# MLP in two passes: up projection as seven block products, squared relu through DRAM, then a down pass over blocks of 512 features

## The edit

The up projection becomes a pass of its own: 32 chunks (16 groups of 256 features, two halves of the tokens), each with seven block products over pairs of token tiles, pairs of feature blocks and two halves of the contraction. A product has 4 contraction blocks in 3 parts, 12 matmuls, of 288 columns (two tiles of one side and 32 sample columns). The squared relu is written to `hid_d` in DRAM for the prompt tokens; the sample rows' down products are made meanwhile, 6 matmuls for each 128 features. The second pass reads `hid_d` and `w_down` again in 8 blocks of 512 features. A block has 7 products for 4 pairs of token tiles, each with 2 contraction blocks in 3 parts, 6 matmuls of 512 columns, accumulated in PSUM. The raw blocks are single buffered, the split parts lie in 6 slots. GpSimd forms the differences of the weights, VectorE those of the hidden values. The residual waits in DRAM (`h2_d`) and is added in later. The tokens' seven inputs for the up products are formed in the lead-in, and turned by 28 groups of 4 transposes and 2 for the sample rows, where 18 groups stood before.

```diff
+XC = 2 * P + 32
+KINDS = ("p1", "p5", "p6", "p2", "p7", "p4", "p3")
+RANK = {kind: r for r, kind in enumerate(KINDS)}
+CHUNKS = 2 * NG
...
+def up_numbers():
+    out = {}
+    for m in range(CHUNKS + 1):
+        here = [("p1", m), ("p5", m), ("p4", m - 1), ("p6", m), ("p3", m - 1), ("p2", m), ("p7", m)]
+        for what in here:
+            if 0 <= what[1] < CHUNKS:
+                out[what] = len(out)
+    return out
...
+ND = NG // 2
+DOWN = ("p1", "p5", "p6", "p3", "p7", "p2", "p4")
+NSLOT = 6
+TAIL = ("p3", "p2", "p7", "p4")
+DOWN_STEPS = [(n, kind, pair) for n in range(ND) for kind in (DOWN if n < ND - 1 else DOWN[:3]) for pair in range(4)]
+DOWN_STEPS += [(ND - 1, kind, pair) for pair in range(4) for kind in TAIL]
+PD_NO = {step: i for i, step in enumerate(DOWN_STEPS)}
...
+TILE_HALF = {"p1": (0, 0), "p2": (0, 0), "p4": (1, 0), "p5": (1, 1), "p7": (1, 1), "p6": (0, 1), "p3": (0, 1)}
+DOWN_PARTS = {"p1": (0, None, 1), "p5": (4, 0, None), "p6": (1, 1, None), "p3": (3, 2, None), "p7": (5, None, 2),
+              "p2": (2, None, 0), "p4": (6, None, 3)}
...
+        h2_d = dram("h2_d", [TOK, D])
+        hid_d = dram("hid_d", [ND, P, 4, 4, 256])
...
+        part_at = (24576, 28672, 16384, 20480, 32768, 40960, 45056)
+        wp_hi = [over(f"wp_hi{r}", at, [P, 4, P], F32R) for r, at in enumerate(part_at)]
+        wp_lo = [over(f"wp_lo{r}", at + 2048, [P, 4, P], F32R) for r, at in enumerate(part_at)]
+        up_raw = [over(f"up_raw{n}", 8192 * n, [P, KD, UC]) for n in range(2)]
...
+        wq = over("wq", 110560, [P, 2, 7, 512])
+        hq = over("hq", 139232, [P, 2, 2, 4, 256])
+        hsum = over("hsum", 155616, [P, 3, 4, 256])
...
+        slot_at = ((0, 4096, 8192, 12288), (16384, 20480, 24576, 28672), (32768, 36864, 40960, 45056),
+                   (191456, 195552, 199648, 203744), (175072, 179168, 183264, 187360), (49152, 53248, 57344, 207840))
+        dw_hi = [over(f"dw_hi{n}", at[0], [P, 2, 512], F32R) for n, at in enumerate(slot_at)]
+        dw_lo = [over(f"dw_lo{n}", at[1], [P, 2, 512], F32R) for n, at in enumerate(slot_at)]
+        da_hi = [over(f"da_hi{n}", at[2], [P, 2, 2, 256], F32R) for n, at in enumerate(slot_at)]
+        da_lo = [over(f"da_lo{n}", at[3], [P, 2, 2, 256], F32R) for n, at in enumerate(slot_at)]
...
+        added = [over(f"added{n}", at, [P, 512]) for n, at in enumerate((62304, 64352, 103392, 105440))]
...
+            def load_quarter(n, m):
+                rows = down_rows[n * 512:(n + 1) * 512, 512 * (m % 2):512 * (m % 2) + 512]
+                sp.dma_start(wq[:, :, m, :], rows.rearrange("(j f p) c -> f p j c", j=2, f=2)[m // 2])\
+                    .then_inc(s_rows[m], 16)
+            def load_hidden(n, quad):
+                dst = hq[:, :, :, quad, :].rearrange("p j h t -> p (j h) t")
+                sp.dma_start(dst, hid_d[n][:, :, quad, :]).then_inc(s_left[quad], 16)
+            def load_down(n):
+                if n == 0:
+                    sp.wait_ge(s_product, UP_NO["p3", CHUNKS - 2] + 1)
+                    for half in range(2):
+                        sp.wait_ge(s_hidst[half], 16 * 2)
+                else:
+                    sp.wait_ge(s_partlo, PARTS_DOWN + 7 * n)
+                load_quarter(n, 0)
+                load_hidden(n, 1)
+                load_quarter(n, 1)
+                load_hidden(n, 2)
+                load_hidden(n, 3)
+                load_quarter(n, 3)
+                load_quarter(n, 2)
+                load_hidden(n, 0)
...
-            def add_copied(g, n, t):
-                pool.wait_ge(s_copied, g * U_ACT + (n + 1))
-                dst = h[:, t, 0:512]
-                pool.tensor_tensor(dst, dst, added[:, n % 2, :], ALU.add).then_inc(s_padd, 1)
-            def add_phase(g, phase):
-                t = 4 * phase
-                for n, tile in enumerate((t, t + 2, t, t + 1, t + 2, t + 3)):
-                    if n >= 2:
-                        pool.wait_ge(s_padd, g * U_ACT + (6 * phase + n))
-                    add_copied(g, 6 * phase + n, tile)
...
+            def down_sums(n):
+                first, second, third, fourth = (wq[:, :, m, :] for m in range(4))
+                pool.wait_ge(s_rows[0], 16 * (ROWS_DOWN[0] + n + 1))
+                pool.wait_ge(s_rows[1], 16 * (ROWS_DOWN[1] + n + 1))
+                pool.tensor_tensor(wq[:, :, 4, :], second, first, ALU.subtract).then_inc(s_dws, 1)
+                pool.wait_ge(s_rows[3], 16 * (ROWS_DOWN[3] + n + 1))
+                pool.tensor_tensor(wq[:, :, 5, :], fourth, second, ALU.subtract).then_inc(s_dws, 1)
+                pool.wait_ge(s_dws, 4 * n + 2)
+                pool.tensor_tensor(second, fourth, wq[:, :, 4, :], ALU.subtract).then_inc(s_dws, 1)
+                pool.wait_ge(s_dws, 4 * n + 3)
+                pool.wait_ge(s_rows[2], 16 * (ROWS_DOWN[2] + n + 1))
+                pool.tensor_tensor(wq[:, :, 6, :], third, second, ALU.subtract).then_inc(s_dws, 1)
+            def add_copied(n, kind, pair):
+                step = (n, kind, pair)
+                if step not in PADD_NO:
+                    return
+                side_, half = TILE_HALF[kind]
+                pool.wait_ge(s_copied, COPY_NO[step] + 1)
+                no = PADD_NO[step]
+                if no >= 1:
+                    pool.wait_ge(s_padd, no)
+                dst = yacc[:, 2 * pair + side_, 512 * half:512 * half + 512]
+                pool.tensor_tensor(dst, dst, added[no % 4], ALU.add).then_inc(s_padd, 1)
+            def add_residual(k):
+                t, half = POOL_HALVES[k]
+                pool.wait_ge(s_hback[t], 32 if k < 4 else 48)
+                dst = yacc[:, t, 512 * half:512 * half + 512]
+                pool.tensor_tensor(dst, dst, res_pool[k % 2], ALU.add).then_inc(s_resp, 1)
...
+            down_sums(0)
+            for n in range(ND):
+                for pair in range(4):
+                    add_copied(n, "p1", pair)
+                if n + 1 < ND:
+                    down_sums(n + 1)
+                    for kind in ("p2", "p4"):
+                        if kind == "p4" and 1 <= n <= 4:
+                            pool.wait_ge(s_padd, PADD_NO[n, "p2", 3] + 1)
+                            for k in range(2 * (n - 1), 2 * n):
+                                add_residual(k)
+                            pool.wait_ge(s_resp, 2 * n)
+                        for pair in range(4):
+                            add_copied(n, kind, pair)
...
+            def down_hi(n, i):
+                kind, slot = DOWN[i], (7 * n + i) % NSLOT
+                k = 7 * n + i - NSLOT
+                if k >= 0:
+                    act.wait_ge(s_product, PRODUCTS_DOWN + PD_NO[k // 7, DOWN[k % 7], 3] + 1)
+                elif i == 0:
+                    act.wait_ge(s_partlo, 7 * NG)
+                elif i < 4:
+                    act.wait_ge(s_product, (0, UP_NO["p2", CHUNKS - 1] + 1, len(UP_NO), len(UP_NO))[i])
+                else:
+                    act.wait_ge(s_unit, CHUNKS)
+                    for half in range(2):
+                        act.wait_ge(s_hidst[half], 16 * NG)
+                w, sums, quad = DOWN_PARTS[kind]
+                left = hq[:, :, :, quad, :] if quad is not None else hsum[:, sums].rearrange("p (j h) t -> p j h t", j=2)
+                if w < 4 and w != 1:
+                    act.wait_ge(s_rows[w], 16 * (ROWS_DOWN[w] + n + 1))
+                else:
+                    act.wait_ge(s_dws, 4 * n + {4: 1, 5: 2, 1: 3, 6: 4}[w])
+                copy(dw_hi[slot], wq[:, :, w, :])
+                if quad is None or quad == 2:
+                    act.wait_ge(s_sums, SUMS_DOWN + 4 * n + {0: 1, 1: 2, 2: 4, None: 3}[sums])
+                else:
+                    act.wait_ge(s_left[quad], 16 * (LEFT_DOWN[quad] + n + 1))
+                copy(da_hi[slot], left).then_inc(s_parthi, 1)
...
+            def product_out(n, kind, pair):
+                step = (n, kind, pair)
+                act.wait_ge(s_product, PRODUCTS_DOWN + PD_NO[step] + 1)
+                bank = ps[pair + (4 if kind == "p2" else 0)]
+                if step in PADD_NO:
+                    no = PADD_NO[step]
+                    if no >= 4:
+                        act.wait_ge(s_padd, no - 3)
+                    dst = added[no % 4]
+                else:
+                    side_, half = TILE_HALF[kind]
+                    dst = yacc[:, 2 * pair + side_, 512 * half:512 * half + 512]
+                copy(dst, bank).then_inc(s_copied, 1)
...
-            def mixed(g, n, first, count, sums):
-                view = sq[:, :, first * P:(first + 2 * count) * P].rearrange("p f (q r t) -> p f q r t", q=count, r=2)
-                a11, a21, a12, a22 = (view[:, f, :, r, :] for f in range(2) for r in range(2))
-                s1, s2, s4 = (sums[:, m] for m in range(3))
-                V.tensor_tensor(s1, a21, a22, ALU.add).then_inc(s_mix_hid, 1)
-                dve.wait_ge(s_mix_hid, g * U_SS + (n + 1))
```

(268 more changed lines are left out.)

1106 lines of the change are left out of this document (636 added, 470 removed).

## The computation

```python
import math, jax, jax.numpy as jnp
D_MODEL, SEQ, DEC_BATCH, DEC_SEQ, D_FF = 1024, 1024, 8, 16, 4096

def rmsnorm(x, g):
    xf = x.astype(jnp.float32)
    y = xf * lax.rsqrt(jnp.mean(xf * xf, axis=-1, keepdims=True) + EPS) * g.astype(jnp.float32)
    return y.astype(x.dtype)

def sq_relu_mlp(hn, w_up, w_down):
    return jnp.square(jax.nn.relu(hn @ w_up)) @ w_down

def reference(...):
    ...
        qa, ka, va, qb, kb, vb = project(rmsnorm(hp, g_attn[l]), w_in[l], pos_p)
        oa = swa_prompt(qa, ka, va, a_sinks[l])
        ob = rmsnorm(diff_prompt(qb, kb, vb, lam), g_subln[l]) * (1.0 - lam_init)
        ...
        hp = hp + jnp.concatenate([oa, ob], axis=-1) @ w_out[l]
        mk, mv = mem_kv(mem_prompt, g_mem[l], w_xkv[l])
        hp = hp + cross_attn(rmsnorm(hp, g_cross[l]), mk, mv, w_xq[l], w_xo[l])
        hp = hp + sq_relu_mlp(rmsnorm(hp, g_mlp[l]), w_up[l], w_down[l])
        ...
    y_prompt = rmsnorm(hp, g_final)
    y_sample = rmsnorm(hs, g_final)
    ...
```

## Baseline

| | before |
|---|---|
| time, median of 3 runs | 1758.14 us (1756.02 to 1760.56) |
| span of the profiled execution | 1755.6 us |
| TensorE busy | 1674.4 us, 95% |
| VectorE busy | 1083.5 us, 62% |
| ScalarE busy | 703.9 us, 40% |
| GpSimd busy | 443.9 us, 25% |
| 1100 to 1700 us: TensorE, VectorE, ScalarE, GpSimd | 600.0, 447.4, 268.5, 210.3 us |
| 1700 to 1740 us: TensorE | 34.8 us |
| 1740 to 1756 us: TensorE | 0.0 us |

### Its profile

The page is one execution under the profiler, slowest core; times in us unless marked ns, Lnnn a source line. Parts: engine busy times, 40 slices in busy tenths (PEclk is TensorE's granted clock), DMA queues, the critical chain, the costliest instruction groups (busy, mean ns, idle before and its releaser), DMA issues.

```text
span 1755.6 us, 30127 instructions
## 1 busy us (share of the span) xinstructions
PE 1674.4 (95%) x11457; PEld 1545.6 (88%) x11457; DVE 1083.5 (62%) x1933; ACT 703.9 (40%) x1405; POOL 443.9 (25%) x541
## 2 busy tenths in 40 slices
PE   7999989997998999999899999999999999999995
PEld 7998889875788999987799999988889999999994
DVE  6557556666565244135324677777777777777777
ACT  5124344575444123024302544444444444444444
POOL 3123322112233011100001133333333333333336
PEclk9999999998999999999999999999999999999998
DMA  6322322256556307257331011110111111101102
GB/s 229 107 77 60 113 66 89 76 168 227 184 194 233 122 25 256 97 180 260 126 127 49 25 48 49 48 48 26 45 48 48 48 48 48 47 26 47 48 12 108
DMA packets 103319, 170.33 MB, mean 97 GB/s; under 512 B 7304, under 2 KB 75528, under 8 KB 101160
## 3 DMA queue, kind: packets, MB, share of 16 engines
q1 hardware_dynamic: 75304, 126.78, 21.3%
q0 software_dynamic: 8160, 22.29, 3.7%
q10 hardware_dynamic: 19760, 19.92, 3.5%
HBM read 138.17 MB, written 31.72 MB: 97 GB/s over the span
## 4 chain that ended last, share of the span: by engine, by line
PE 88%; DVE 4%; ACT 3%; issue 2%; DMA 1%; POOL 1%; SPq 0%; ACTq 0%; DVEq 0%; POOLq 0%
PE banks L2260 26%; PE banks L2680 23%; PE banks L2690 20%; PE banks L2306 5%; PE banks L2577 2%; PE banks L2455 2%; PE banks L2248 2%; PE banks L2485 1%; PE banks L2557 1%; PE banks L2525 1%; PE banks L2546 1%; ACT probs L1365 1%; PE banks L2435 1%; PE banks L2395 1%; DVE probs L1851 1%
## 5 line engine op out<-in xcount | busy, mean ns | idle before, releaser
L1125 POOL TENSOR_TENSOR h<-h,added 128x512 f32<-128x512 f32 x188 | 256.9, 1374 | 496.6 <-ACT added L1174 482.1
L2260 PE MATMUL banks<-w_hi,xt_hi 128*128 128x256 f32 x1224 | 354.1, 289 | 12.0 <-DVE xt_lo L1651 4.8
L2260 PE MATMUL banks<-w_hi,xt_lo 128*128 128x256 f32 x1224 | 343.5, 281 | 0.0
L2260 PE MATMUL banks<-w_lo,xt_hi 128*128 128x256 f32 x1224 | 343.5, 281 | 0.0
L2680 PE MATMUL banks<-xt_hi,w_hi 128*128 128x384 f32 x768 | 258.4, 336 | 0.0
L2680 PE MATMUL banks<-xt_hi,w_lo 128*128 128x384 f32 x768 | 258.1, 336 | 0.0
L2680 PE MATMUL banks<-xt_lo,w_hi 128*128 128x384 f32 x768 | 258.1, 336 | 0.0
L2127 DVE TENSOR_TENSOR h<-h,banks 128x512 f32<-128x512 f32 x304 | 206.7, 687 | 74.9 <-PE banks L2690 72.7
L2260 PEld LDWEIGHTS banks<-w_hi,xt_hi 128*128 128x128 f32 x1224 | 232.0, 190 | 19.6 <-issue 8.2
L2260 PEld LDWEIGHTS banks<-w_lo,xt_hi 128*128 128x128 f32 x1224 | 232.2, 190 | 0.0
L2260 PEld LDWEIGHTS banks<-w_hi,xt_lo 128*128 128x128 f32 x1224 | 231.9, 189 | 0.0
(11 more groups left out here) (273 smaller groups left out, 3285.0 us busy)
## 6 DMA issues: line engine op xcount, KB each, us to landing
w_raw<-in_w_up SPq DMA_DIRECT2D x16, 1024.0 KB, 5.4
w_raw<-in_w_down SPq DMA_DIRECT2D x16, 1024.0 KB, 4.8
w_raw<-in_w_xkv ACTq DMA_DIRECT2D x8, 1024.0 KB, 7.0
vc_diff<-in_cache_diff_v SPq DMA_DIRECT2D x8, 1024.0 KB, 5.5
w_raw<-in_w_in ACTq DMA_DIRECT2D x7, 1024.0 KB, 5.4
ktc_diff<-in_cache_diff_k SPq DMA_DIRECT2D x5, 1024.0 KB, 6.8
scaled<-mix_d SPq DMA_DIRECT2D x9, 512.0 KB, 5.7
h_d<-h SPq DMA_DIRECT2D x1, 4608.0 KB, 15.6
```

The costliest lines, as they stand in the source:

```text
L1125: pool.tensor_tensor(dst, dst, added[:, n % 2, :], ALU.add).then_inc(s_padd, 1)
L2260: last = mm(out, xt[:, k, tok:tok + P], w[:, k, :], start=(k == 0 and n == 0), stop=(k == KD - 1 and n == 2))
```

## Expected

VectorE and GpSimd taking turns were to bound the down pass, 46 us a block against TensorE's 39. From 1714 us with TensorE the limit, 49 us and some 25 us of allowances led to 1785 us, range 1722 to 1825.

## On the chip

The kernel now needs 6.6% more time.

The kernel takes 1873.3 us (median of 4 runs, 1872.49 to 1874.73) against 1757.2 us: ratio 1.0656, 95% interval 1.064 to 1.0672. It is 116 us slower. The profiled execution's span is 1872.9 us (1755.6 before).

A forecast was written before the change was run, and what follows sets the result against it.

The forecast's parts named there:

- would take turns in the down pass: Down pass: VectorE and GpSimd alternate when both read SBUF, at least 46 us a block, 7 us over TensorE, 49 us in all.
- TensorE's sum: Whole kernel: if TensorE stayed the limit everywhere, the kernel would lose about 44 us, giving 1714 us.
- A matmul of 288 columns: Up pass: estimated at 0.13 us each, 351 us for 2688, against about 400 us for 2304 of 384 columns.
- 48.5 us with its allowance: Down pass block: 46 us at the least, plus 2 to 3 us for turn taking and waiting for the next block.
- The sum counted 18 operations of VectorE and 16 of GpSimd: Down pass block: 18 x 1.14 + 12 x 1.3 + 4 x 2.5 = 46 us at the least.
- with the 11 us of PSUM additions hidden beside GpSimd: Down pass block: VectorE's 16 additions from PSUM, 11 us, run beside GpSimd and add nothing to the 46 us.
- the next block's loads at 2 MB: Down pass: the wait for 2 MB of the next block in single buffers is part of the 2 to 3 us allowed.
- 5 us of transposes: Lead-in: 48 more transposes cost perhaps 5 us.
- counted as 8 us: Down pass: 8 us allowed at its start, within some 25 us together with 2 to 3 us a block.

## Looking back

### Why the prediction was right about the side and wrong about the size

It said slower, 1785 us with a range to 1825, because VectorE and GpSimd would take turns in the down pass. The measured time was 1873 us, 88 us more. The side and the mechanism were right. Two terms were too small: the block of the down pass, by 27 us, and the standstills of TensorE where one stage meets the next, by 68 us (36 in the lead-in, 32 at the start and the end of the down pass).

**The main cause is the one named.** While they run into each other, a VectorE operation with two operands in SBUF and a GpSimd operation that reads SBUF exclude each other for nearly their whole length: 1.14 us of VectorE and 1.28 us of GpSimd alone become one of each in 2.1 to 2.24 us, and a difference of 2.4 us turns a VectorE sum of 1.2 us into one of 3.4. That by itself is 105 us: with GpSimd's additions and differences cut to one column and every load and wait kept the kernel took 1767.7 us, with VectorE's sums and low parts cut instead 1772.0 us (one run each), and in both a block took 38.3 us, about TensorE's own time, instead of 52.4. Each engine alone has room; the two lengths add. The Trainium skill states this in "SBUF — State Buffer", section "Who interferes with whom": a VectorE instruction with two SBUF inputs contends with a GpSimd instruction that reads SBUF, over a shared port pair that is an exclusive lock. The trace agrees: the additions from PSUM, with one input in SBUF, stayed at 0.68 us throughout, and with VectorE's sums cut to 4 elements one of them still took 2.01 us on average beside GpSimd's differences.

**TensorE's sum held.** A matmul of 288 columns was taken as 0.130 us. The dense up pass has 721 matmuls in 100 us, so a chunk of 84 with 6 of 512 columns takes 12.48 us; less 6 x 0.232 that is 0.132 each. Up, down and the added transposes without any standstill would have been about 40 us less than before, where the sum said 44.

**The block was sized too low, 48.5 us with its allowance against 52.4 on average.** Over seven blocks the miss is (52.4 - 48.5) x 7 = 27 us. Two steps failed.

The first is a term that is missing. The sum counted 18 operations of VectorE and 16 of GpSimd, and left out the additions of the residual, two on each engine in four of the blocks. Those four blocks took 55.1 us and the next one, which adds none, 51.6: some 3.5 us each, 14 us in all.

The second is "with the 11 us of PSUM additions hidden beside GpSimd". In the block from 1571 to 1627 us only 2.7 of the 10.9 us of additions from PSUM ran beside GpSimd. Twelve of the sixteen fall just where GpSimd has nothing to do: the loads of the next block start when the last part of this one is split, VectorE then does these 12 additions in 7 to 10 us, and GpSimd waits for the weights for 11 to 13 us. When they land, what needs turns comes at once. With the loads of the later blocks left out, 10.4 of the 10.9 us ran beside GpSimd, a block with the residual fell from 55.1 to 47.5 us and the kernel to 1819.9 us. The load is no cause by itself: without turns, 38.3 us a block were reached with all loads. (The prediction also put the next block's loads at 2 MB; they are eight of 512 KB, 4 MB.)

**The lead-in was counted as 5 us of transposes, its standstills as nothing; with the slower clock around them they cost about 36 us.** From 960 us to the last up matmul at 1414.8 us are 455 us. The work in it is 2688 x 0.132 + 29 x 6 x 0.232 = 395 us, and some 24 for the rest of the projection and the transposes (19 in the kernel before, and 5 for the added transposes, an estimate). TensorE stood 22 us between 960 and 1050 us, and the granted clock in those stretches was 0.86 to 0.87; from 995 to 1005 us it was 0.50, the lower of the two levels (1.2 GHz), and TensorE had stood for 5.2 us before 995. There the trace shows a chain of one token pair at a time: TensorE waits 5.2 us for VectorE's scaled rows and, before the first up matmul at 1002.3 us, 2.8 us for the low part of the weights, which VectorE makes after them. "TensorE: Matmul & The Clock Gate", section "Loop structure matters more than you think", in the Trainium skill says that a long wait between matmuls makes the engine go cold; the rows agree as far as they go. No run isolated the lead-in.

**The start and the end of the down pass were counted as 8 us and cost about 40.** From the last up matmul to the last matmul of the kernel, 1414.8 to 1864.5 us, are 450 us for 1344 + 18 matmuls of 0.232 us, 316 us. So TensorE loses 134 us; (52.4 - 39) x 7 = 94 of them are those of the seven blocks, and 40 are left for the start and the end. At the end the four pairs of tiles are finished one after the other, each product waiting for VectorE's addition of the one before on the same pair: 8.2 us a pair for 24 matmuls of 5.6 us, which is 10 of the 40. The stretch is the same in the kernel with GpSimd's small operations (6.01 us busy in 8.00). The rest is a remainder: it is read from the trace and not isolated, and some 15 us of it go with the turns, since that kernel gained 107 us of span, 92 of them in its seven blocks. The tail behind the last matmul is 8 us, against 20 before.

Put together: between 960 us and the end the kernel after would need 52 us less than before if TensorE were dense (40 from the matmuls, 12 from the shorter tail). It loses 36 in the lead-in, 94 in the blocks and 40 at the start and the end of the pass: -52 + 36 + 94 + 40 = 118, against 117.3 between the spans. It has to come out, since two of the terms are what is left of a stretch when the matmuls are taken off; it says where the time went, not why. It also shows why 1767.7 us, with hardly a turn left, isn't below 1757: the lead-in's 36 us and some 25 at the start and the end stay, and eat the saving.

### What to carry to other kernels

Before work is dealt between VectorE and GpSimd, add the lengths of all VectorE operations with two SBUF operands and of all GpSimd operations in a period: they are one resource, and here they came to 46 us a block, 50 with the residual, where TensorE needed 39. Then look when each falls due: the operations of VectorE that read PSUM are the cover for GpSimd, and a single-buffered load can place GpSimd's idle time exactly there. A saving in matmul columns must also pay for the standstills at the joints of the new stages, which here, the turns apart, took some 60 us for 40 saved.

### What the runs showed of the hardware beyond the expectation

- With work of both kinds waiting, the two engines alternate operation by operation: from 1595 to 1612 us of the kernel after, eight of each. Short ones are held up too: with VectorE's sums and low parts cut to one column, low parts of 2 elements took 0.81 us on average and sums of 4 elements 2.01 us beside a GpSimd difference, while the additions from PSUM stayed at 0.68 us.
- GpSimd needs 1.28 us for 512 elements and 2.40 us for 1024 alone, 2.09 and 3.2 to 3.4 us when it alternates with VectorE; ScalarE's copies of 1024 elements stay at 1.05 to 1.08 us through all of it.
- TensorE's matmuls of 256, 288, 384 and 512 columns follow each other at 0.117, 0.132, 0.173 and 0.228 to 0.232 us at granted clock 1.00: down to 256 columns a smaller width lost hardly anything per column, 0.457 ns against 0.453.
